# A two-layer encoder block: order of the first loads, of the gates' decays, and of the last conditioning unit

## What was changed

The first four conditioning units, with c, the identity and the bias ahead of them, are issued before anything else large: x comes behind the fourth on the sync engine's queue, most constants behind the first projection unit, and the small loads of ScalarE and GpSimd wait for the fourth unit. The angles of the rotary part move on VectorE from the start to behind the first splits, and their sines on ScalarE behind the gates' input. The row sums of the gates and `g_after` move from behind the last projection unit into the one before it; the decays are made between the splits of the last one. The decays' buffer is an own one. exp(G) goes straight into the buffer of q_dec, and its chunk ends into two small ones. kk is multiplied ahead of v, and qk behind Y. The last conditioning unit of layer 1 is streamed and multiplied behind the feed-forward, with a copy of silu(c) that GpSimd makes there; two fillers of TensorE around `kk` and `b_row` are redistributed.

```diff
-COND_BATCHES = (tuple((0, u) for u in FIRST_COND), tuple((0, u) for u in range(4, N_COND)) + tuple((1, u) for u in range(3)),
-                tuple((1, u) for u in range(3, N_COND)))
+COND_BATCHES = (tuple((0, u) for u in FIRST_COND), tuple((0, u) for u in range(4, N_COND)) + tuple((1, u) for u in range(2)),
+                tuple((1, u) for u in range(2, 11)), ((1, 11),))
+ROWS_BATCHES = 3
...
-    order += c(0, 7) + e(3) + c(0, 8, 9, 10, 11) + c(1, *range(N_COND))
+    order += c(0, 7) + e(3) + c(0, 8, 9, 10, 11) + c(1, *range(11))
     order += [("ev_out", 0), ("ev_out", 1)]
-    order += [("ffn_up", i) for i in range(FFN // 256)] + [("ffn_down", i) for i in range(6)]
+    order += [("ffn_up", i) for i in range(FFN // 256)] + [("ffn_down", i) for i in range(6)] + c(1, 11)
...
-        U, AXs, eG, dec, kbT, kbg = (part(NTH, P) for _ in range(6))
+        U, AXs, kbT, kbg = (part(NTH, P) for _ in range(4))
+        dec = sb("dec", [P, NTH * P])[:].rearrange("p (n j) -> p n j", n=NTH)
...
                 load(s, source(key))
+                if key == ("cond", 0, FIRST_COND[-1]):
+                    sp.dma_start(xs[:], x[0].rearrange("(t p) d -> p t d", p=P)).then_inc(S["x_in"], 16)
+                if key == ("ev_in", 0):
+                    sp.dma_start(cst[:, 2 * P:], consts[:, 2 * P:N_FIRST]).then_inc(S["consts_in"], 16)
...
 # TensorE, in norms(), which runs inside the projection of ("ev_in", 4)
+                pe.wait_ge(S["g_rhs"], 1)
+                for t in range(NT):
+                    bank, full = to_fill(pe, "g_row", t)
+                    mm(bank[:], ones, g_rhs[:, GH * t:GH * t + GH], start=True, stop=True).then_inc(full, 1)
+                bank, full = to_fill(pe, "g_after")
+                mm(bank[:, 0:NTH], cpart["after"], g_tok, start=True, stop=True).then_inc(full, 1)
...
             project(("ev_in", 3), 0, second=norm_rows, second_at=(2, 0))
-            cond_rows(2)
-
-            pe.wait_ge(S["g_rhs"], 1)
-            for t in range(NT):
-                bank, full = to_fill(pe, "g_row", t)
-                mm(bank[:], ones, g_rhs[:, GH * t:GH * t + GH], start=True, stop=True).then_inc(full, 1)
             pe.wait_ge(S["b_rhs"], 1)
             for t in range(NT):
                 bank, full = to_fill(pe, "b_row", t)
                 mm(bank[:], ones, b_rhs[:, GH * t:GH * t + GH], start=True, stop=True).then_inc(full, 1)
             cond_rows()
...
                     last.then_inc(full, 1)
-            cond_rows()
+            cond_rows(2)
             for t in range(NT):
                 pe.wait_ge(S["y0_ready"], t + 1)
...
             down("ffn_down", (ffT_hi, ffT_lo), 6, FFN // P, ffn_between)
+            pe.wait_ge(S["c_again"], 1)
+            cond_rows(1, zc_again)
             for key in END_COND[1]:
...
 # ScalarE's start
+            act.wait_ge(S["c_in"], 16)
+            f(c_row, c_row, ACT.Silu).then_inc(S["c_act"], 1)
+            weights(act, "cond", 0, FIRST_COND[-1])
+            act.dma_start(ab_w, ...).then_inc(S["abw_in"], 16)
+            act.dma_start(conv_rows, ...).then_inc(S["convw_in"], 16)
             act.dma_start(posi[:], ...).then_inc(S["positions_in"], 16)
-            act.dma_start(cst[:, 2 * P:], consts[:, 2 * P:N_FIRST]).then_inc(S["consts_in"], 16)
-            act.dma_start(xs[:], x[0].rearrange("(t p) d -> p t d", p=P)).then_inc(S["x_in"], 16)
...
 # VectorE
-            turns()
+            dve.wait_ge(S["x_in"], 16)
+            modulate(0, 0)
             narrow_lo(ab_w, 1)
+            turned(0)
+            split_to(BUFS)
             bank, free = filled(dve, "convT")
             nc.vector.tensor_copy(conv_w, bank[:, 0:48]).then_inc(free, 1)
-            dve.wait_ge(S["x_in"], 16)
-            modulate(0, 0)
-            turned(0)
-            split_to(BUFS)
+            turns()
             taken(dve, "ab")
...
+            decays(0)
+            taken(dve, "l2")
...
+            decays(1)
+            split_part(3, 3)
...
+            decayed("kk", aD)
             for t in range(NT):
                 bank, free = filled(dve, "v_tok", t)
                 tt(quad(vb, t), heads(bank), per_row(quad(beta, t), P), ALU.mult).then_inc(free, 1)
...
                 tt(quad(Y, t), over_all(ident, GH), quad(amasks[0], t), ALU.subtract).then_inc(S["y0_ready"], 1)
+            decayed("qk", qkT)
...
 # GpSimd
+            weights(pool, "cond", 0, FIRST_COND[-1])
             pool.dma_start(alog, ev_a_log.broadcast_to([P, GH])).then_inc(S["gates_in"], 16)
...
+            filled(pool, "ffn_T", FFN // 256 - 1)
+            G.then(nc.gpsimd.memset(zc_again, 0.0))
+            nc.gpsimd.tensor_copy(zc_again[:, :, 31], cT).then_inc(S["c_again"], 1)
```

More of the change, by code:

```diff
@@ L108, in psum_plan @@
     for key in plan:
-        if key[0] == "cond_rows":
+        if key[0] == "cond_rows" and key[1] < ROWS_BATCHES:
             use(ROWS_BANK, *key)
-            if key == ("cond_rows", len(COND_BATCHES) - 1):
+            if key[1] == ROWS_BATCHES - 1:
                 turn, shared = 0, 8
@@ L156, in pe_order @@
     o = [("cT",), ("cond_rows", 0)]
-    o += [("cond", 0, u) for u in FIRST_COND] + [("convT",)] + [("hT", 0, i) for i in range(4)] + [("abT",), ("ab",)]
+    o += [("cond", 0, u) for u in FIRST_COND] + [("hT", 0, i) for i in range(4)] + [("abT",), ("ab",), ("convT",)]
     o += [("ev_in", u, i) for u in range(3) for i in range(4)]
     o += [("ev_in", u, t) for u in (5, 4) for t in range(NT)] + [("l2",)]
+    o += [("g_row", t) for t in range(NT)] + [("g_after",)]
     o += [("ev_in", 3, t) for t in range(NT)] + [("l2_row", i) for i in range(4)]
-    o += [("g_row", t) for t in range(NT)] + [("b_row", t) for t in range(NT)] + [("g_after",)]
+    o += [("b_row", t) for t in range(NT)]
     o += [("k_tok", t) for t in range(NT)] + [("v_tok", t) for t in range(NT)]
@@ L184, in pe_order @@
     o += [("ffn_down", t, h) for t in range(NT) for h in range(2)] + [("ffn_T", FFN // 256 - 1)]
-    o += [("cond", *key) for key in END_COND[1]] + [("hT", 3, i) for i in BY_TILE[:2]]
+    o += [("cond_rows", 3)] + [("cond", *key) for key in END_COND[1]] + [("hT", 3, i) for i in BY_TILE[:2]]
     for h in range(RH):
@@ L256 @@
     "l2_diag rope_done k_raw g_rhs b_rhs exp_row dec_exp e_col q_dec level_mask y0_ready score_sub sink_sub "
-    "prob_exp sink_exp v_first ssq_ready o_rstd z_w mix_ready resid_var resid_rstd ln_done ffn_silu down_units "
+    "prob_exp sink_exp v_first ssq_ready o_rstd z_w mix_ready c_again resid_var resid_rstd ln_done ffn_silu down_units "
     "od_rope od_gate ret_var ret_rstd ret_y route_in route_exp rank_in over_ready picks_ready slots_out slots_in rows_in w_hi w_lo w_lo_pool "
@@ L403, in trunk @@
         g_a, g_b, g_c, g_d = (tiny(NTH) for _ in range(4))
+        e_end = (g_a, g_d)
         alog, dtb = tiny(GH), tiny(GH)
@@ L412, in trunk @@
         ff_s, ff_a = low(2, NT, 256), low(2, NT, 256)
+        zc_again = ff_s.rearrange("p a t n -> p (a t n)")[:, 0:KC * 63].rearrange("p (k m) -> p k m", k=KC)
         low = carver(arena[:, OWN_AT + 2 * RH * RV // P * SEQ:TRIG_AT])
@@ L719, in _, with cond_rows @@
             rows_next = [0]
-            def cond_rows(n=1):
+            def cond_rows(n=1, z=zc):
                 for l, u in cond_order[rows_next[0]:rows_next[0] + n]:
                     b = BATCH_OF[l, u]
-                    bank, full = to_fill(pe, "cond_rows", b) if (l, u) == COND_BATCHES[b][0] else (banks[ROWS_BANK], None)
+                    bank, full = to_fill(pe, "cond_rows", b) if (l, u) == COND_BATCHES[b][0] else (banks[fills["cond_rows", b][0]], None)
                     _, w = weights(pe, "cond", l, u)
@@ L730, in cond_rows @@
                         j = k % 4
-                        last = mm(bank[32 * j:32 * j + 32, :], zc[:, k, 31 - col:63 - col], w[:, k],
+                        last = mm(bank[32 * j:32 * j + 32, :], z[:, k, 31 - col:63 - col], w[:, k],
                                   start=(l, u) == COND_BATCHES[b][0] and k < 4, stop=False)
@@ L737, in cond_rows @@
                                       bias_rows[0:96], start=False, stop=True)
-                        last.then_inc(bank_full[ROWS_BANK], 1)
+                        last.then_inc(bank_full[fills["cond_rows", b][0]], 1)
                 rows_next[0] += n
@@ L818, in _ @@
                 cond(0, u)
+            turn(0, h_ready(0))
+            pe.wait_ge(S["nw_lo"], 1)
+            narrow("ab", ab_rows)
             pe.wait_ge(S["convw_in"], 16)
@@ L821, in _ @@
             nc.tensor.transpose(bank[:, 0:48], conv_rows, ident[0:48, 0:48]).then_inc(full, 1)
-            turn(0, h_ready(0))
-            pe.wait_ge(S["nw_lo"], 1)
-            narrow("ab", ab_rows)
             for u in range(3):
@@ L872, in _ @@
             cond_rows()
-            bank, full = to_fill(pe, "g_after")
-            mm(bank[:, 0:NTH], cpart["after"], g_tok, start=True, stop=True).then_inc(full, 1)
             for i in range(4):
@@ L1028, in _ @@
```

(61 more changed lines are left out.)

## The program it belongs to

```python
def reference(x, c, ...):                       # x 256 x 1024, c 1024
    c_act = jax.nn.silu(c)
    for layer in range(2):
        mod = c_act @ cond_w[layer] + cond_b[layer]          # 1024 x 6144 weights a layer
        sh_m, sc_m, g_m, sh_f, sc_f, g_f = split(mod, 6)
        h = x * (1.0 + sc_m) + sh_m
        y = even_mixer(h, ...) if layer == 0 else retention_mixer(h, ...)
        x = layer_norm(ALPHA * x + g_m * y, ...)
        h = x * (1.0 + sc_f) + sh_f
        y = swiglu(h, ...) if layer == 0 else moe_swiglu(h, ...)
        x = layer_norm(ALPHA * x + g_f * y, ...)

# in even_mixer, gated delta rule, chunks of 64 (G = cumsum of the log decays g):
    decay = where(tril, exp(G[..., :, None] - G[..., None, :]), 0)
    a = where(strict, (k * beta) @ k^T * decay, 0)
    sol = triangular_solve(a + I, [v * beta, k * beta * exp(G)])
    qk = where(tril, q @ k^T * decay, 0)
    q_dec, k_dec, chunk_decay = q * exp(G), k * exp(G_end - G), exp(G_end)
    # then a scan over the chunks
```

## Where the time went without the edit

| | before |
|---|---|
| time, median of 3 runs | 1685.43 us |
| the profiled execution | 1683.41 us, span 1681.5 us |
| granted TensorE clock, mean | 0.983 |
| TensorE (PE) busy | 1602.5 us, 95% |
| VectorE (DVE) busy | 1289.4 us, 77% |
| ScalarE (ACT) busy | 1010.4 us, 60% |
| GpSimd (POOL) busy | 104.3 us, 6% |
| DMA | mean 306 GB/s |
| chain that ended last | PE 91%, DVE 4%, DMA 2%, ACT 1% |

### Its profile

One profiled execution on the slowest core, in us unless ns is written; L12 is line 12 of the kernel. 1 busy time (PEld: TensorE's weight loads), 2 busy tenths in 40 slices (PEclk: granted clock), 3 DMA queues, 4 the chain that ended last, 5 costly groups with the idle time before them and its releaser, 6 DMA issues.

```text
span 1681.5 us, 20080 instructions
## 1 busy us (share of the span) xinstructions
PE 1602.5 (95%) x7810; PEld 1289.5 (77%) x7810; DVE 1289.4 (77%) x1176; ACT 1010.4 (60%) x868; POOL 104.3 (6%) x78
## 2 busy tenths in 40 slices
PE   3899999999989999699999999999999999999996
PEld 1785766888868888578888888888888888888875
DVE  1675657655577665889898898898898988988987
ACT  0452335444354553377777777777777777777775
POOL 0003110200001002010000000000000000000004
PEclk9999999999999999799999999999999999999998
DMA  9579596954545544499999999999999999999994
GB/s 327 198 279 336 209 366 213 299 188 167 211 135 175 191 152 139 164 350 396 376 388 377 377 389 372 385 389 369 384 389 370 388 383 373 389 385 362 389 377 151
DMA packets 234370, 515.33 MB, mean 306 GB/s; under 512 B 8936, under 2 KB 40960, under 8 KB 234176
## 3 DMA queue, kind: packets, MB, share of 16 engines
q1 hardware_dynamic: 228272, 491.99, 79.9%
q10 hardware_dynamic: 2992, 11.79, 2.0%
q0 software_dynamic: 3008, 10.20, 2.0%
HBM read 507.15 MB, written 13.11 MB: 309 GB/s over the span
## 4 chain that ended last, share of the span: by engine, by line
PE 91%; DVE 4%; DMA 2%; ACT 1%; issue 1%; POOL 0%; POOLq 0%; SPq 0%; DVEq 0%
PE bank L752 27%; PE bank L754 27%; PE bank L753 27%; PE bank L731 2%; PE bank L923 2%; DMA ring<-in_cond_w 2%; PE bank L1189 1%; PE bank L747 1%; PE bank L1101 1%; PE bank L1171 0%; DVE w_lo L1679 0%; PE bank L764 0%; PE bank L1180 0%; PE bank L984 0%; PE bank L1132 0%
## 5 line engine op out<-in xcount | busy, mean ns | idle before, releaser
L1679 DVE TENSOR_TENSOR w_lo<-ring,w_hi 128x2048 fp32r<-128x2048 f32 x336 | 764.7, 2290 | 104.3 <-ACT w_hi L1564 102.3
L1564 ACT ACTIVATE w_hi<-ring 128x2048 fp32r<-128x2048 f32 x334 | 640.5, 1918 | 195.2 <-PE bank L754 190.3
L752 PE MATMUL bank<-w_lo,heT_hi 128*128 128x512 f32 x896 | 353.9, 395 | 3.8 <-DVE w_lo L1679 2.2
L754 PE MATMUL bank<-w_hi,heT_hi 128*128 128x512 f32 x896 | 349.9, 391 | 0.0
L753 PE MATMUL bank<-w_hi,heT_lo 128*128 128x512 f32 x896 | 349.1, 390 | 0.0
L1668 DVE TENSOR_TENSOR w_part<-ring,w_part 128x1024 fp32r<-128x1024 f32 (+1 forms) x162 | 201.1, 1250 | 164.1 <-ACT w_part L1316 158.7
L1316 ACT ACTIVATE w_part<-ring 128x1024 fp32r<-128x1024 f32 (+1 forms) x162 | 169.2, 1049 | 234.1 <-PE bank L754 219.5
L752 PEld LDWEIGHTS bank<-w_lo,heT_hi 128*128 128x128 f32 x896 | 168.4, 188 | 39.0 <-issue 5.9
L754 PEld LDWEIGHTS bank<-w_hi,heT_hi 128*128 128x128 f32 x896 | 168.2, 188 | 35.7
L753 PEld LDWEIGHTS bank<-w_hi,heT_lo 128*128 128x128 f32 x896 | 168.5, 188 | 33.5
L752 PE MATMUL bank<-w_part,hT_hi 128*128 128x512 f32 (+1 forms) x448 | 178.8, 399 | 6.1 <-DVE hT_lo L1659 5.0
(11 more groups left out here) (345 smaller groups left out, 1532.4 us busy)
## 6 DMA issues: line engine op xcount, KB each, us to landing
ring<-in_moe_w_up SPq DMA_DIRECT2D x224, 1024.0 KB, 8.6
ring<-in_moe_w_down SPq DMA_DIRECT2D x112, 1024.0 KB, 7.3
ring<-in_cond_w SPq DMA_DIRECT2D x24, 2048.0 KB, 10.0
ring<-in_ffn_w_up SPq DMA_DIRECT2D x22, 1024.0 KB, 8.2
ring<-in_od_w_in SPq DMA_DIRECT2D x8, 2048.0 KB, 7.9
ring<-in_ev_w_in SPq DMA_DIRECT2D x5, 2048.0 KB, 10.1
ring<-in_ffn_w_down SPq DMA_DIRECT2D x5, 2048.0 KB, 7.5
ring<-in_od_w_in SPq DMA_DIRECT2D x8, 1024.0 KB, 7.7
```

The lines of the kernel that those rows point to most:

```text
L752: mm(bank, lhs[0], rhs[1], start=start, stop=False)
L754: return mm(bank, lhs[0], rhs[0], start=False, stop=stop)
L1564: f(w_hi[:, n % 3], half_landed(act, it, u, half), ACT.Copy) \
L1679: tt(w_lo[:, buf], at, w_hi[:, buf].bitcast(F32), ALU.subtract).then_inc(S["w_lo"], 1)
```

## Expected

Two serial stretches in the first 160 us were taken as the bound: waits for conditioning weights, then VectorE's chain. The terms 9 + 9 + 1.5 - 1.5 = 18 us gave 1667.5 us, range 1660 to 1677.

## Timing with the edit

Faster: a run takes 0.78% less time than it did.

The changed kernel takes 1673.11 us (median of four runs, 1671.11 to 1673.54), the kernel before 1685.55 us beside it. The ratio is 0.9922, with a 95% interval of 0.991 to 0.9934: about 13 us faster by the ratio, 12.4 us by the medians. The profiled execution took 1673.54 us with a span of 1671.7 us, at a granted clock of 0.985 on average.

The account below looks back on a forecast made before the run.

Parts of the forecast that it names:

- the first loads: Kernel start: four conditioning units alone land at about 25.8 us, not 34.8, starting modulation about 9 us earlier.
- the decays: VectorE's chain from 141.17 us: decays and masking go into earlier idle time, qk behind Y; 9 us won.
- the moved unit: Unit behind the feed-forward: 1.85 us off TensorE's chain, back where TensorE waits for a layer norm; 1.5 us won.
- the angles: Angles (4 us of VectorE) and sines now stand between the first splits; 1.5 us taken off the gain.

## Afterwards

### Why the prediction was right, and which terms were too large

The prediction was faster by 18 us, to 1667.5 us with a range of 1660 to 1677; measured were 1673.1 us, 12.4 us faster (13.1 us by the ratio). It was the sum of four terms: 9 us for the first loads, 9 us for the decays, 1.5 us for the moved unit, and 1.5 us taken off for the angles. The direction and the first term were right; the terms for the decays and the moved unit were too large.

In the traces of the two kernels the gain adds up like this. The fourth conditioning unit lands 8.2 us earlier. On the way to the end of the last projection unit 2.9 us of that are lost: 2.0 us by the row sums of the gates, which now lie there, 0.5 us by the angles, the rest ahead of the first product. The stretch from there to the first level of the solve is 8.1 us shorter. Behind the feed-forward the moved unit costs 1.7 us. Together that is about 11.7 us at the first turned tile of layer 1.

**The first loads are the main cause.** It was forecast that four units alone on the DMA engines land at about 25.8 us and not 34.8, worth 9 us. They landed at 26.6 us. With the first loads and the order that goes with them as the only change, the kernel was 9.6 us faster than before (ratio 0.9943, 0.993 to 0.9956). The order without the loads gave a ratio of 1.0001. So most of the measured gain comes from which bytes go first, though not by their number alone. Before, the DMA engines also carried x (1 MB), constants (0.7 MB) and small loads while everything waited for the four units. The table of DMA queues of the kernel before, 2 to 35 us, gives packets, MB, and the time of the packets as a share of the 16 engines' time; q1 is the sync engine's queue, q10 ScalarE's with x and the constants, q0 GpSimd's:

```profile
q1 hardware_dynamic: 4689, 9.13, 76.7%
q10 hardware_dynamic: 1738, 1.83, 17.2%
q0 software_dynamic: 128, 0.07, 8.1%
```

Of 33 us that is 5.7 us for ScalarE's queue and 2.7 us for GpSimd's four small loads of 72 KB together, and the sum of 8.4 us fits the 8.2 us. In the changed kernel neither queue moves anything from 2 to 26.5 us. No run moves GpSimd's loads alone. The forecast counted what the four units need by themselves; it named the other loads, but not what each of them takes.

**The angles cost little.** 1.5 us were taken off for angles and sines between the first splits. From the first product of the projection to the first filler TensorE took 12.3 us and not 11.8, with a wait of 0.26 us for the split behind the angles, and the order alone changed no time.

**The decays: 9 us forecast, 4 to 5 us in the traces.** The step that failed was to take VectorE's chain, the 17 us from the first decay to the last part of Y, as the stretch's limit, and to count the wait for the row sums as won where they only move. The chain of waits names one engine at a time; TensorE's own busy time in the same stretch of the kernel before was nearly full. The table of stretches of the kernel before, 134 to 164 us (TensorE's busy us stand first), and then the timeline's only waits of TensorE in it:

```profile
134.00:164.00 30.00, 27.15 (x190) 15.23 (x190) 16.56 (x29) 7.76 (x14) 10.82 (x8) 0.94 0.88 319
```

```profile
156.29 0.66 PE L900 MATMUL bank<-cst,norm 128*128 128x128 f32 x4 [1.83 <-DVE norm L1915]
...
157.97 1.12 PE L900 MATMUL bank<-cst,norm 128*128 128x128 f32 x4 [1.02 <-DVE norm L1915]
```

From the end of the last projection unit to the first level TensorE took 27.1 us before and 19.0 us after. Of these 8.1 us, 2.9 us were idle time, 1.9 us a filler unit that is no longer there, and some 2.4 us row sums (1.98 us for the sums and 0.39 us for the rest of the decay) that are only done earlier, where TensorE is busy too; the rest is not accounted for. After, TensorE is full nearly from end to end, 19.74 of 20 us from 130 to 150:

```profile
130.00:150.00 20.00, 19.74 (x158) 10.94 (x157) 10.54 (x14) 2.94 (x6) 8.35 (x6) 1.00 0.77 277
```

So without the filler unit and the row sums, which cost 2.0 us further ahead, 4.2 us are left for the decays. With the decays alone put back the stretch took 26.0 us with one filler unit fewer than before, so VectorE's chain did hold TensorE up there; but what its removal can win ends where TensorE is full. The first level came 4.8 us later in that kernel, and it was slower by 2.3 us (ratio to the kernel before 0.9936, against 0.9922 for the whole change), which is within the noise of about 3 us.

**The moved unit: not TensorE's 1.85 us, but the stream.** It was counted at 1.5 us, by TensorE's time for its products, and was to come back behind the feed-forward where TensorE waits anyway. Alone this comes to almost nothing: behind the feed-forward the unit pushes the first weights of layer 1 back, and the lead falls there from 13.3 to 11.6 us. ScalarE's timeline of the changed kernel, 434 to 475 us, shows it:

```profile
445.88 1.06 ACT L1323 ACTIVATE w_part<-ring 128x1024 fp32r<-128x1024 f32 x1 [4.20 <-DMA ring<-in_od_w_in]
```

But with the unit put back the kernel lost 3.4 us (ratio 0.9942 against 0.9922), and TensorE waited 2.84 us for it near 225 us. Each unit is 2 MB, 5.4 us at the 387 GB/s that the engines moved when full, and in the changed kernel TensorE came to the last of them as it landed. In the traces the decays and the moved unit need each other: the output projection began at 234.5 us with the loads alone, at 234.8 us with loads and decays, at 235.2 us with loads and unit, and at 229.9 us with all three. In the times this can't be told as surely: loads and decays together gave 0.9942, the loads alone 0.9943, the whole change 0.9922. On top of the loads, decays and unit are worth 3.5 us together, give or take 3, and not the 10.5 us of the sum.

**What stays open.** With only the first loads put back, so with decays and unit but without the loads, the kernel was 9.1 us faster than before (ratio 0.9946), while the loads alone won 9.6 us. That is 18.7 us against 13.1 us for both, and the 5.6 us between them, give or take 4, are just clear of the noise. In the traces the same gap stands at the output projection: 8.7 us ahead of the kernel before with the loads alone, 10.1 us with decays and unit, 13.3 us with both. 3.3 us of it are TensorE's clock between the third and the fourth filler, a way that took 18.2 us before, 16.6 us with the loads alone, 18.5 us with decays and unit, and 20.2 us with both, at a granted clock of 0.70 from 105 to 110 us. This is no price of the combination, since the kernel with only the last unit put back has the same program up to there and took 18.5 us at a clock of 1.00. Another part is the start, where the kernel without the changed loads took 13.7 us from the landing of the fourth unit to the first product with the gates' weights, against 16.4 us before and 16.8 us in the changed kernel: it had the higher clock over the fourth unit and the gates' 32 KB load early, while in the changed kernel this load holds ScalarE for 4.6 us. One profile of each kernel can't say how much of the 5.6 us in the times is such chance. An early issue of the small load gave 1672.0 us, not told apart from 1673.1 us.

### What to carry to other kernels

Ahead of the first compute, order the loads by when they are needed, and keep the DMA engines for what the first product waits for; here 1.7 MB and 0.13 MB of small loads, all of which could wait, cost the start 8 us. Before a chain on one engine is counted as won, read the busy row of the other engines in the same stretch: fillers turn one engine's wait into the next engine's limit, and work that is only moved ahead costs its time where it goes. Count a filler that streams its weights by its transfer as well as by its products.

### What the runs showed of the hardware that was not expected

Small loads can cost the DMA engines far more than their bytes. GpSimd's four loads of 72 KB took 2.7 us of all 16 engines' time at the start of the kernel before (8.1% of 33 us), as much as 1 MB at 387 GB/s; from 2 to 10 us the engines were busy (share 0.99) and moved only 233 GB/s. Issued behind the fourth unit, the same loads took 0.8 us (1.3% of 60 us).

A load of 32 KB on ScalarE's queue took 13.2 us to land while the sync engine's queue kept the DMA engines full (share 1.05 to 1.10); issued at about 2.2 us it took 9.7 us. The Trainium skill, "DMA: Bandwidth & Descriptors", section "Issuing engines are not separate DMA queues", says that loads of all issuing engines run on the same 16 DMA engines and interleave. The trace agrees: on a queue of its own the small load still took longer than two of the 2 MB units need at 387 GB/s (10.8 us). The Trainium skill, "DMA: Bandwidth & Descriptors", section "Specifications", asks for at least 512 B in a piece for the full rate. This load has pieces of 32 B (8 values), and no run here separates that effect from the queueing.

One conditioning unit's 16 thin products took 1.85 to 1.92 us at a granted clock of 1.00, and 3.68 us for the first unit of the changed kernel, after 6.8 us in which TensorE waited. The ratio of 2.0 is that of the two levels of 2.4 and 1.2 GHz; the table of stretches nevertheless gives a clock of 1.00 for 10 to 20 us, so the low level is read from the durations there. Kernels with the same first loads had the low clock over different units: the fourth unit took 3.40 us in the kernel before (granted clock 0.71 from 35 to 40 us) and 1.92 us with the loads put back (1.00), although it landed at the same time (34.82 and 34.90 us). With the loads put back the first product with the gates' weights came 13.7 us after that landing. In the kernel with the order alone changed, which has these loads and this order too, it came 16.2 us after it. A single profile near such a start is uncertain by 2 to 3 us.
